# Four conditioning tiles and the first norm ahead of the projection, eight tiles moved into the heads, inputs in order of use, recursion in quadrants

**Profile.** How to read it: one execution, slowest core, us unless ns; L and a number is a source line. 1 busy time by engine, 2 the same in 40 slices (tenths; PEclk the granted TensorE clock), 3 DMA queues, 4 the chain that set the end, 5 groups by cost and what they waited for, 6 DMA issues and landing times. The chain is left out here.

```text
span 2412.1 us, 26939 instructions
## 1 busy us (share of the span) xinstructions
PE 2146.2 (89%) x11538; PEld 1359.6 (56%) x11538; DVE 493.3 (20%) x1063; ACT 343.0 (14%) x748; POOL 217.3 (9%) x228
## 2 busy tenths in 40 slices
PE   3799979999899996679999987999899899989896
PEld 1375657777778884458887865333333333333433
DVE  0155325455321111220001123001000010000102
ACT  0221222222120001211000212000000000000001
POOL 0011065654000000000000000000000000000000
PEclk9689989999999998689999997999999999999998
DMA  8711224444323333112244004999979989999883
GB/s 341 323 70 70 105 105 169 172 171 156 138 105 140 153 143 151 68 70 105 108 171 192 35 1 193 385 401 425 427 327 425 428 370 384 424 428 383 363 349 162
DMA packets 40758, 550.74 MB, mean 228 GB/s; under 512 B 4544, under 2 KB 6592, under 8 KB 6848
## 3 DMA queue, kind: packets, MB, share of 16 engines
q1 hardware_dynamic: 38736, 541.61, 55.3%
q10 hardware_dynamic: 1904, 7.42, 0.8%
HBM read 547.96 MB, written 1.05 MB: 228 GB/s over the span
## 5 line engine op out<-in xcount | busy, mean ns | idle before, releaser
L1171 PE MATMUL ps<-arena,ring 128*128 128x256 f32 x1408 | 316.1, 383 | 8.1 <-ACT arena L398 8.1
L1171 PEld LDWEIGHTS ps<-arena,ring 128*128 128x128 f32 x1408 | 269.9, 192 | 47.7 <-issue 8.8
L1916 PE MATMUL ps<-ring,arena 128*64 128x512 f32 (+1 forms) x608 | 247.4, 564 | 0.0
L1915 PE MATMUL ps<-ring,arena 128*64 128x512 f32 (+1 forms) x544 | 217.5, 557 | 22.1 <-DMA ring<-weights 21.4
L1915 PE MATMUL ps<-arena 128*64 128x512 f32 (+1 forms) x480 | 190.2, 552 | 11.9 <-DMA arena<-weights 8.2
L552 PE MATMUL ps<-arena,ring 128*128 128x256 f32 (+1 forms) x512 | 172.1, 494 | 0.0
L1916 PE MATMUL ps<-arena 128*64 128x512 f32 (+1 forms) x416 | 161.0, 542 | 0.0
L1184 PE MATMUL ps<-arena,ring 128*128 128x256 f32 x704 | 158.8, 378 | 0.0
L1915 PEld LDWEIGHTS ps<-ring,arena 128*64 128x64 f32 x544 | 74.8, 141 | 146.2 <-issue 136.1
L457 PE MATMUL ps<-arena,ring 128*128 128x256 f32 x640 | 145.0, 390 | 9.2 <-ACT arena L398 4.1
L1949 PE MATMUL ps<-arena 128*64 128x512 f32 (+1 forms) x656 | 135.6, 615 | 12.8 <-issue 7.1
(11 more groups left out here) (307 smaller groups left out, 2355.4 us busy)
## 6 DMA issues: line engine op xcount, KB each, us to landing
ring<-weights SPq DMA_DIRECT2D x178, 2048.0 KB, 12.4
arena<-weights SPq DMA_DIRECT2D x76, 2048.0 KB, 19.7
ring<-weights SPq DMA_DIRECT2D x6, 1024.0 KB, 5.3
arena<-tokens ACTq DMA_DIRECT2D x1, 2048.0 KB, 24.4
arena<-consts ACTq DMA_DIRECT2D x1, 1572.0 KB, 13.6
ring<-weights SPq DMA_DIRECT2D x1, 1536.0 KB, 7.0
arena<-params ACTq DMA_DIRECT2D x1, 1410.0 KB, 10.2
arena<-tokens ACTq DMA_DIRECT2D x1, 1024.0 KB, 35.9
```

Source lines behind the costliest of these rows:

```text
L1171: mm = nc.tensor.matmul(core.ps[:, f % banks, half * T:(half + 1) * T], tile[:, k, j * P:(j + 1) * P], rhs[:, k], start=(k == 0), stop=(k ...
L1915: first = mm(bank[0:64, 0:t.cols], tokens[:, k], wa[:, k], start=(k == 0), stop=(k == KT - 1))
L1916: last = mm(bank[64:128, 0:t.cols], tokens[:, k], wb[:, k], start=(k == 0), stop=(k == KT - 1))
```

**Starting point.**

| what | value |
| --- | --- |
| median time, 3 runs | 2412.07 us |
| the profiled execution: time, span | 2414.18 us, 2412.1 us |
| TensorE busy over the span | 2146.2 us (89%) |
| 20 to 40 us: TensorE busy, DMA rate | 0.00 us, 369 GB/s |
| 60 to 80 us and 80 to 100 us: TensorE busy, DMA rate, granted clock | 15.39 us, 428 GB/s, 0.78; 15.96 us, 428 GB/s, 0.62 |
| 100 to 120 us: TensorE, VectorE, ScalarE busy | 10.81, 8.96, 8.60 us |
| 200 to 300 us (projection): TensorE busy | 100.00 us |
| 490 to 520 us (heads): TensorE, VectorE, ScalarE, GpSimd busy | 27.91, 14.55, 7.88, 20.27 us |
| 600 to 640 us (end of the heads): TensorE busy, DMA rate | 32.00 us, 158 GB/s |

**Computes.**

```python
mod = silu(c) @ w_mod + b_mod                 # 6 x 1024 outputs: shift, scale, gate (mixer), shift, scale, gate (FFN)
h = rms_norm(all_tokens) * norm1_g * (1 + scale) + shift   # context rows use silu(c_ctx)
q, k, v, gate, beta, g = split(h @ gdn_w_in)  # convolution and SiLU on q, k, v
# per head and direction, in chunks of 128 tokens:
#   T = inverse(I - L), L strictly triangular, 128 x 128
#   v_new = T (v - k state) ..., state = decay * state + k^T v_new, o = q state + attend v_new
x = x + gate_mixer * (norm(o) * silu(gate)) @ w_out
x = x + gate_ffn * ffn(norm2(x), shift_ffn, scale_ffn)
# the second block takes mods[l] = silu(c_2) @ ada_w[l] + ada_b[l], l = 0, 1
```

**Change tried.** The stream begins with the four `w_mod` tiles of shift and scale of the mixer, then the projection's eight, then the other eight of `w_mod`. A new function `opening` issues all inputs on the queue of the weights: parameters and early constants, two tiles, the tokens, five tiles more, then the late inputs. In it TensorE makes the rows of the four tiles with the norm's sums after the second, ScalarE and VectorE do the norm up to y; scaling and shifting stay in `gdn_project`. `gdn_heads` takes 32 conditioning tiles instead of 24: two before the first head's levels, three per head, six beside the last head's state chain. For levels under 64, T, R and RT are computed as two 64 x 64 diagonal quadrants per chunk; the last level writes its product into R's bank, and RT's bank is zeroed once.

```diff
-CONSTS = dict(ident=P, gather=STRIP, ones=P, incl0=P, incl1=P, strict0=P, strict1=P, **{f"level{s}": P for s in (1,) + LEVELS})
+CONSTS = dict(gather=STRIP, ones=P, incl0=P, incl1=P, ident=P, strict0=P, strict1=P, **{f"level{s}": P for s in (1,) + LEVELS})
 CCOLS, N_CONSTS = offsets(CONSTS)
+EARLY_CONSTS = CCOLS["ident"].start
 N_CONSTS_2 = 4 * 2 * T + 2 * T + EXPERTS * EXPERTS + 4 * P + EXPERTS
...
 def stream_plan():
 
-    return (column_tiles(6 * D) + column_tiles(4 * D) + column_tiles(6 * D) * DEPTH_2 + column_tiles(D) + ffn_tiles(FFN)
+    return (column_tiles(2 * D) + column_tiles(4 * D) + column_tiles(4 * D) + column_tiles(6 * D) * DEPTH_2 + column_tiles(D) + ffn_tiles(FFN)
             + column_tiles(D) + [3 * P * KT] + column_tiles(D) + ffn_tiles(FFN)
...
-def load_inputs(core, loads):
-
-    nc = core.nc
-    landed = core.sem("inputs_landed")
-    with nc.Block(no_gpsimd_drain=True) as block:
-        @block.sync
-        def _(sp):
-            core.w.issue(sp, RING)
-
-        @block.scalar
-        def _(act):
-            for dst, src in loads:
-                act.dma_start(dst, src).then_inc(landed, 16)
-            act.wait_ge(landed, 16 * len(loads))
-
-
 MOD_TILES = 6 * D // GROUP
+NORM_TILES = 2 * D // GROUP
+MOD_REST = MOD_TILES - NORM_TILES
 
 
 def condition_rows(core, pe, cond, rows):
@@ -305,44 +292,77 @@
     return mm
 
 
-def conditioning(core, cond, bias, mod):
+def opening(core, early, middle, late, late_landed, cond, windows, bias, mod, buf, norm):
 
     nc, w = core.nc, core.w
-    rows_ready, rows_copied, columns_ready, chain = (core.counted(s) for s in ("mod_rows", "mod_rows_sb", "mod_columns", "chain"))
-    at = core.at
-    buf = core.take(2, GROUP)
-    core.at = at
+    S = {s: core.counted(s) for s in ("cleared", "silu_done", "mod_rows", "mod_rows_sb", "mod_columns", "mod_added")}
+    early_landed, middle_landed = core.sem("early_landed"), core.sem("middle_landed")
     with nc.Block(no_gpsimd_drain=True) as block:
         @block.sync
         def _(sp):
-            w.issue(sp, w.taken + MOD_TILES + RING)
+            for dst, src in early:
+                sp.dma_start(dst, src).then_inc(early_landed, 16)
+            w.issue(sp, NORM_TILES // 2)
+            for dst, src in middle:
+                sp.dma_start(dst, src).then_inc(middle_landed, 16)
+            w.issue(sp, RING)
+            for dst, src in late:
+                sp.dma_start(dst, src).then_inc(late_landed, 16)
+            w.issue(sp, NORM_TILES + RING)
 
         @block.tensor
         def _(pe):
-            for g in range(MOD_TILES + 1):
-                if g < MOD_TILES:
-                    if g >= 2:
-                        pe.wait_ge(*rows_copied.at(g - 1))
-                    condition_rows(core, pe, cond, core.ps[:, g % 2]).then_inc(rows_ready.up(1), 1)
+            def rows(g):
+                condition_rows(core, pe, cond, core.ps[:, g]).then_inc(S["mod_rows"].up(1), 1)
+
+            def columns(g):
+                pe.wait_ge(*S["mod_rows_sb"].at(g + 1))
+                return condition_columns(core, buf[:, g], core.ps[:, NORM_TILES, 4 * CONDS * g:4 * CONDS * (g + 1)])
+
+            pe.wait_ge(early_landed, 16 * len(early))
+            pe.wait_ge(*S["silu_done"].at(1))
+            for g in range(NORM_TILES):
+                rows(g)
                 if g:
-                    pe.wait_ge(*rows_copied.at(g))
-                    tr = condition_columns(core, buf[:, (g - 1) % 2], core.ps[:, 2, 4 * CONDS * (g - 1):4 * CONDS * g])
-            tr.then_inc(columns_ready.up(1), 1)
-            pe.wait_ge(*columns_ready.at(1))
+                    last = columns(g - 1)
+                if g == NORM_TILES // 2 - 1:
+                    norm.sums_on_tensor(pe)
+            last = columns(NORM_TILES - 1)
+            last.then_inc(S["mod_columns"].up(1), 1)
+            pe.wait_ge(*S["mod_columns"].at(1))
             w.tell(pe.nop())
 
         @block.scalar
         def _(act):
-            for g in range(MOD_TILES):
-                act.wait_ge(*rows_ready.at(g + 1))
-
-                nc.scalar.activation(buf[:, g % 2], core.ps[:, g % 2], ACT.Copy).then_inc(rows_copied.up(1), 1)
+            def copy(g):
+                act.wait_ge(*S["mod_rows"].at(g + 1))
+                nc.scalar.activation(buf[:, g], core.ps[:, g], ACT.Copy).then_inc(S["mod_rows_sb"].up(1), 1)
+
+            act.wait_ge(early_landed, 16 * len(early))
+            act.wait_ge(*S["cleared"].at(3))
+            inputs = core.col("cond", KT, CONDS)
+            nc.scalar.activation(cond[:, :, 0:CONDS], inputs, ACT.Silu).then_inc(S["silu_done"].up(1), 1)
+            for n, r in enumerate((0, CONDS - 1)):
+                at = (MOD_REST, STRIP)[n] - 1
+                nc.scalar.activation(windows[n][:, :, at:at + 1], inputs[:, :, r:r + 1], ACT.Silu).then_inc(S["silu_done"].up(1), 1)
+            for g in range(NORM_TILES // 2):
+                copy(g)
+            act.wait_ge(middle_landed, 16 * len(middle))
+            norm.squares_on_scalar(act)
+            norm.root_on_scalar(act)
+            for g in range(NORM_TILES // 2, NORM_TILES):
+                copy(g)
 
         @block.vector
         def _(dve):
-            dve.wait_ge(*columns_ready.at(1))
-            nc.vector.tensor_tensor(mod, core.ps[:, 2, 0:48 * CONDS].rearrange("p (f r) -> p f r", r=CONDS)[:, :, 0:2],
-                                    along(bias, 2), ALU.add).then_inc(chain.up(1), 1)
+            for a in (cond, *windows):
+                nc.vector.memset(a, 0.0).then_inc(S["cleared"].up(1), 1)
+            dve.wait_ge(middle_landed, 16 * len(middle))
+            norm.y_on_vector(dve)
+            dve.wait_ge(early_landed, 16 * len(early))
+            dve.wait_ge(*S["mod_columns"].at(1))
+            nc.vector.tensor_tensor(mod, core.ps[:, NORM_TILES, 0:16 * CONDS].rearrange("p (f r) -> p f r", r=CONDS)[:, :, 0:2],
+                                    along(bias, 2), ALU.add).then_inc(S["mod_added"].up(1), 1)
...
     def on_tensor(self, pe):
+        self.sums_on_tensor(pe)
+
+    def on_scalar(self, act):
+        self.squares_on_scalar(act)
+        self.root_on_scalar(act)
+        self.out_on_scalar(act)
+
+    def on_vector(self, dve):
+        self.prepare_on_vector(dve)
+        self.y_on_vector(dve)
+
+    def sums_on_tensor(self, pe):
...
         @block.tensor
         def _(pe):
             mm = nc.tensor.matmul
-            norm.on_tensor(pe)
...
-            norm.on_scalar(act)
+            norm.out_on_scalar(act)
...
-            norm.on_vector(dve)
+            norm.prepare_on_vector(dve)
...
-    TILES = DEPTH_2 * MOD_TILES
+    TILES = MOD_REST + DEPTH_2 * MOD_TILES
+    assert TILES == STRIP
     order = ((0, 1, 2, 3), (1, 0, 3, 2))
     ZONE = 2 * CHUNKS * P
+    HALF = P // 2
+    HALVES = (slice(0, HALF), slice(HALF, P))
 
     def bank(b):
         return b.rearrange("p (c n) -> p c n", c=CHUNKS)
@@ -720,6 +765,11 @@
 
         a = xy[:, h % 2, 0, which * CHUNKS * P + c * P:which * CHUNKS * P + (c + 1) * P]
         return bass.AP(a.tensor, a.offset, [list(a.ap[0]), [2 * s, P // (2 * s)], [ZONE + s, 2], [1, s]])
+
+    def half_mixed(h, which, c, s, rows):
+
+        a = xy[rows, h % 2, 0, which * CHUNKS * P + c * P + rows.start:which * CHUNKS * P + c * P + rows.stop]
+        return bass.AP(a.tensor, a.offset, [list(a.ap[0]), [2 * s, HALF // (2 * s)], [ZONE + s, 2], [1, s]])
...
-            def condition(u):
-                if u >= TILES:
-                    return
+            def condition():
+                u = told[0]
+                told[0] += 1
+                window, at = (windows[0], MOD_REST - 1 - u) if u < MOD_REST else (windows[1], STRIP - 1 - u)
                 tile = w.take(pe).rearrange("p (k c) -> p k c", k=KT)
                 for kk in range(KT):
                     j = kk % STREAMS
-                    last = mm(C_[j * STRIP:(j + 1) * STRIP], window[:, kk, STRIP - 1 - u:2 * STRIP - 1 - u], tile[:, kk],
+                    last = mm(C_[j * STRIP:(j + 1) * STRIP], window[:, kk, at:at + STRIP], tile[:, kk],
                               start=(u == 0 and kk < STREAMS), stop=(u == TILES - 1 and kk >= KT - STREAMS))
                     if kk == 0:
                         w.tell(last)
@@ -844,14 +896,17 @@
                     if i == 11:
                         attention_products(h)
                     if i in (3, 8, 12):
-                        condition(3 * h + (3, 8, 12).index(i))
+                        condition()
 
             decays(0)
+            condition()
             products(0)
+            condition()
+            pe.wait_ge(*S["rt_clear"].at(1))
             for h in range(HEADS):
                 pe.wait_ge(*S["masked"].at((NL + 1) * h + 1))
                 if h:
-                    pe.wait_ge(*S["x_added"].at((NL - 1) * h))
+                    pe.wait_ge(*S["y_added"].at(NL * h))
                 for c in range(CHUNKS):
```

(108 more changed lines are left out.)

**Estimate beforehand.** DMA was taken to set the pace until the projection, with TensorE about 93% busy in the heads. Start minus 68, quadrants minus 28, moved tiles plus 4: 2412 - 68 - 28 + 4 = 2320 us, range 2298 to 2344.

**Effect.** Faster: a run takes 4.0% less time than it did.

The changed kernel takes 2317.91 us (median of 4 runs, 2315.02 to 2319.9), against 2413.4 us for the kernel before in the same job (2411.53 to 2416.06). The ratio is 0.9603, with a 95% interval of 0.9586 to 0.9619: minus 95.5 us, or 4.0%. The profiled execution took 2315.02 us with a span of 2313.0 us.

The account below looks back on a forecast made before the run.

Parts of the forecast that it names:

- The step on the start: Before the projection: with fewer bytes first and the norm overlapped, the projection starts near 59 us instead of 127.34, minus 68.
- The step on the quadrants: In the heads' levels: 120 groups fall from 0.89 to about 0.45 us; half of 53 us counted, minus 28.
- The step on the moved conditioning tiles: Two tiles before the first level, six in the tail: 15 us of TensorE, mostly in idle time, plus 4.
- The other side that I had named: In the heads: quadrants don't overlap, each costing a full instruction; plus 107 instead of minus 28, 2455 us; slower 0.02.

**Why the prediction was right.**

2320 us was forecast with a range of 2298 to 2344, and 2317.9 us was measured. The total is right, but two terms of the sum were mis-sized, by 8 and 7 us in opposite directions: that it lies within 2 us is luck.

**The main cause** of the 95.5 us is the earlier start of the projection: its first weight matmul moved from 127.34 to 61.04 us, minus 66.3 us, forecast as minus 68. The addition of the biases, which ends the conditioning, splits this up. It ran at 90.29 us in the kernel before, at 79.23 in the changed kernel with all twelve conditioning tiles back ahead of the projection, and at 41.27 in the changed kernel:

```profile
90.29 0.26 DVE L344 TENSOR_TENSOR arena<-ps,arena 128x96 f32<-128x96 f32 x1 [50.43 <-PE ps L304]
```

- Eight 2 MB tiles fewer ahead of the projection are worth 38 us. With them put back alone, the projection started at 99.29 us, 38.3 later, and the kernel took 2348.03 us.
- The norm under the tiles is worth 17.3 us: from the addition of the biases to the first weight matmul the trace has 37.1 us before (90.29 to 127.34) and 19.8 after (41.27 to 61.04), and with twelve tiles it still has 20.1 (79.23 to 99.29). No run moves the norm back alone; this share is read from the traces.
- The conditioning itself is faster by 11.1 us even with twelve tiles (90.29 to 79.23). In the kernel before a block waited for all inputs until 38.94 us, so the first conditioning matmul ran at 40.92 and no tile of the ring of five came free before that. From 30 to 50 us the DMA moved 218 GB/s, against 422 with the new opening and twelve tiles. At the 428 GB/s of 60 to 100 us that is about 9.5 us of DMA time, an estimate. No run puts this wait back alone, so that it is the cause is read from the traces and not tested.

38.0 + 17.3 + 11.1 is 66.3 us, up to rounding. The place of the inputs matters too: with all of them issued by ScalarE on its own queue, beside the weights, the projection started at 71.84 us, 10.8 later, and the kernel took 2330.34 us. How much of that is the order stays open, since in that kernel ScalarE was also held for 19.58 us by issuing its last load. The tokens landed 8.9 us later than in the change, but ScalarE's first activation on them, at 33.02 us, no longer waited for them.

**The step on the start held in the sum, with slips in its parts.** It said that the DMA sets the pace until the projection. In the kernel before that holds for the later tiles, but not while the ring stood full behind the wait for all inputs. It gave 38.94 us for the first conditioning matmul; that is ScalarE's first instruction behind the wait, and the matmul ran at 40.92. It counted 1.6 MB of first loads; the DMA view shows 292.5 and 208 KB. The DMA moved 284 GB/s in the first 10 us and not 428, so the tokens still landed near 22 us, where 20 was forecast. The scaling was to begin near 39 us, behind the last row groups and columns; it began at 42.33, since VectorE's way to y ended last (31.67 to 41.35 us), which the sum left out. The biases' addition stands behind y in VectorE's order and ran at 41.27. The slips partly cancel.

**The step on the quadrants had the mechanism right and the size wrong, twice.** A group is the four products, one for each chunk, of T, R or RT at one level. The step said that a pair of 64 x 64 quadrants overlaps and halves a group, from 0.89 to 0.45 us, and that half of the saving comes through: minus 28 us, where 36 were measured. With the two halves of the same products in turn, instead of alternating, the kernel took 2345.67 us, 28 us more, so the overlap is there. But a group doesn't halve, once its neighbours are counted. The same seven steps of a head, three of them quadrant groups, take 4.18 us before and 3.31 after, 0.29 us less for each group and not 0.44. Timeline of TensorE in the kernel before:

```profile
602.67 1.16 PE L866 MATMUL ps<-arena 128*128 128x128 f32 x8
603.67 0.60 PE L811 MATMUL ps<-arena 128*128 128x128 f32 x4
604.11 0.60 PE L770 MATMUL ps<-arena 128*128 128x128 f32 x4
604.55 1.13 PE L874 MATMUL ps<-arena 128*128 128x128 f32 x8
605.51 1.06 PE L877 MATMUL ps<-arena 128*128 128x128 f32 x8
606.41 0.61 PE L826 MATMUL ps<-arena 128*128 128x128 f32 x4
606.85 1.06 PE L866 MATMUL ps<-arena 128*128 128x128 f32 x8
```

and in the changed kernel, the same steps:

```profile
336.05 0.68 PE L923 MATMUL ps<-arena 64*64 64x64 f32 x16
336.66 0.71 PE L863 MATMUL ps<-arena 128*128 128x128 f32 x4
337.21 0.60 PE L821 MATMUL ps<-arena 128*128 128x128 f32 x4
337.74 0.68 PE L934 MATMUL ps<-arena 64*64 64x64 f32 x16
338.25 0.63 PE L939 MATMUL ps<-arena 64*64 64x64 f32 x16
338.81 0.71 PE L878 MATMUL ps<-arena 128*128 128x128 f32 x4
339.36 1.11 PE L925 MATMUL ps<-arena 128*128 128x128 f32 x8
```

Part of what is missing lies in the full products beside the quadrants: two of them took 0.44 us before (603.67 to 604.11) and take 0.55 now (336.66 to 337.21). The Trainium skill, page "TensorEngine Tiling (Array Packing)", section Key Properties, says that a change of tiling mode drains TensorE. The 0.1 us more that each of these steps takes agree with it in sign; no run here isolates the drain.

The second size is the share that comes through. I counted half, since VectorE, ScalarE and GpSimd stay in the loop. 120 groups at 0.29 us are 35 us, and with full products put back alone the kernel took 2354.32 us, 36 more. TensorE's saving comes through nearly whole: over the seven periods from the first to the last head it was busy for 240.31 us with full products and for 203.43 with quadrants, 36.9 less, and the periods became 33.5 us shorter. Busy for 271.63 of 287 us before (325 to 612 us), it was the limit of the heads, and after the change it still is: 231.35 of 251 (257 to 508 us), with VectorE at 138.49 and GpSimd at 156.58. The two errors, a group's saving too large and its share too small, pull in opposite directions.

The other side that I had named, quadrants that don't overlap and cost as much as full products each (2455 us), didn't come about.

**The step on the moved conditioning tiles failed in size:** 4 us were forecast, since they were to lie mostly in idle time. The six tiles in the tail, where the last head's state chain runs behind its last level, alone cost 10.7 to 10.9 us, nearly their full 6 x 1.85 = 11.1. Two comparisons show it: the last head takes 53.4 us with them and 42.7 without, quadrants in both; 57.8 with and 46.9 without, full products in both. I had taken the tail for mostly idle. Its idle gaps on TensorE before the change add up to only 3.6 us, and 2.6 of them are still there after it. The widest, twice 0.96 us, are unchanged, as each tile stands behind the wait and not in it:

```profile
618.50 0.71 PE L811 MATMUL ps<-arena 128*128 128x128 f32 x4 [0.96 <-DVE arena L1056]
```

before, and after

```profile
518.76 0.71 PE L863 MATMUL ps<-arena 128*128 128x128 f32 x4 [0.96 <-DVE arena L1123]
519.40 1.92 PE L837 MATMUL ps<-ring,arena 128*32 128x512 f32 x16
```

The two tiles ahead of the first level cost nothing that shows: from the first decay product to the first transpose there are 10.8 us before (310.31 to 321.06) and 10.4 after (242.63 to 253.00).

So the sum by what was measured is -66.3 for the start, -36 for the quadrants and +11 for the tail, -91 us. The other 4 us are not assigned. The traces show 1.8 us of difference between the start of the projection and the first head's transpose, and 3.0 behind the heads, where the program is nearly the same; the four runs of the changed kernel spread over 4.9 us.

**What to carry to other kernels.**

Count the bytes that must land before the first bound stage can start, and move what that stage doesn't need behind it: eight tiles of 2 MB gave 38 us at the start and cost 11 us later. See also what the first loads hold up: before the change the DMA moved only 218 GB/s from 30 to 50 us, while a full ring stood behind the wait for all inputs. Where an engine is over 90% busy in a stage, as TensorE here, what is taken off it can come through nearly whole (33.5 of 36.9 us); look for idle time gap by gap before counting on it to hide added work. Here products that use only diagonal blocks gained from quadrants mainly because neighbours in program order use different rows and columns: 28 of 36 us hung on the order.

**What the runs showed of the hardware that was not expected.**

- Issuing a DMA can hold the engine that issues it: with all inputs on its queue, ScalarE's last input load, 48 KB, took 19.58 us to issue (16.75 us in the kernel before), and its activations waited behind it. In the changed kernel SyncE, which computes nothing, issues the inputs; its last load took 27.29 us.
- Alternating 64x64 quadrants in float32: the eight products of a group take 0.51 to 0.61 us from start to start where four full ones take 0.90 to 1.00 in the same places, and about 0.75 us when the four of one half stand together. The Trainium skill, page "TensorE: Matmul & The Clock Gate", section on packing small matmuls, says that products on different tile positions run at the same time; the busy time of the same 1920 instructions, 85.0 us alternating and 124.0 in turn, agrees.
- A queue of their own did not bring the tokens in sooner: on ScalarE's queue, beside five weight tiles, the 2 MB landed 28.7 us after their issue, on the weights' own queue and behind two tiles 19.4 us after it. The same program start gave 16.4 us in the trace with full products.
